# Moving the operands of the three-pass products by 64 bytes in SBUF, on one Trainium2 core

## The chip, the cores and the metric

One core of one Trainium2 chip runs the whole program in one launch. The metric is the device time of one execution in microseconds. Three runs of the kernel before gave 2074.14, 2075.02 and 2082.01 us; the median, 2075.02 us, is what the change is compared with.

## What is computed

A two-layer hybrid network of 256 tokens of width 1024, followed by a second network of one layer, all in float32:

```python
for i in range(DEPTH):                        # DEPTH = 2
    x = x + 0.5 * swiglu(rms_norm(x, ffn1_norm[i]), ...)      # 1024 -> 2816 -> 1024
    h = rms_norm(x, mix_norm[i]); proj = h @ w_in[i]          # SSD scan and attention
    x = x + concat([y_ssd, y_att]) @ w_out[i]
    x = x + 0.5 * swiglu(rms_norm(x, ffn2_norm[i]), ...)
...                                            # second network, on the same 256 tokens
u = modulate(rmsnorm(h, g_norm1)); y = hybrid_mixer(u, ...)   # u @ w_in, conv, gated attention, w_out
u2 = modulate(rmsnorm(h, g_norm2)); y2 = hierarchical_moe(u2) # 32 experts, 2 for each token
```

Nearly all of the time goes into products of 256 rows with weights that are read once from HBM.

## The kernel before

**How a product is made.** TensorE multiplies 128x128 tiles. To keep float32 accuracy at the faster float32r rate, each operand is split into a high part (rounded) and a low part (what is left). A product is then made in three passes by one helper (L818 to L822), which every large stage calls:

```python
def three(dst, wh, wl, mh, ml, start, stop, **kw):
    pe.matmul(dst, wh, ml, start=start, stop=False, **kw)          # L820
    pe.matmul(dst, wl, mh, start=False, stop=False, **kw)          # L821
    return pe.matmul(dst, wh, mh, start=False, stop=stop, **kw)    # L822
```

The first factor is stationary (it is loaded into the array as 128 columns, a LDWEIGHTS in the trace, engine PEld), the second one moves through it (256 or 512 columns of 4 bytes). While one product moves, the stationary tile of the next one is loaded.

**The stages in order of time.** The first network runs four feed-forward stages, f0 to f3: f0 about 14 to 197 us, f1 440 to 633, f2 634 to 820, f3 1062 to 1246 us of the span. In each, `gate_up` makes 48 products of 256 columns for a block of 128 hidden columns (weights `high_b` and `ring_low` stationary, the rows `xhl` moving). `down_turned` (f0 to f2) then makes 24 products of 256 columns (`high_r`, `ring_d_low` stationary, the gated product `hidhl` moving); `down` in f3 makes 12 products of 512 columns with `hidhl` stationary. Between f0 and f1, and between f2 and f3, `ssd_and_projections` makes products with `xhl` moving (the first 8 blocks) and then, in `project`, with `xhl` stationary and the weights moving; `attention_and_out` makes the product with `w_out` row by row (`out_row`, `acc<-...` in the trace). Rows 0 and 1 are plain float32; of the fourteen others, the high parts of the stationary weights lie in `ring_d_low` for eight (rows 4 to 7 and 10 to 13) and in a buffer `in_z` for six (rows 2, 3, 8, 9, 14, 15); the moving operands are `xhl` (high part) and the "low turned rows" in `high_b` (low part, `y_low_of`). One row is 24 products, three for each of 8 output tiles, with the same six operands' buffers.

The second network's input product (`cols_split`, `toks_split`, 1265 to 1470 us) uses `u2h`, in the buffer `u2_rows`, and `u2l`; its `w_out` product (`w_out2`, 1468 to 1486 us) uses `in_rT` and `in_v2` with 512 moving columns. The experts (1500 to 2062 us) gather 64 tokens for each expert; their rows `ue` (also in `u2_rows`) are stationary at L1560 and L1562, `he` (in `hidhl`) at L1586 and L1587, and 512 columns of weights move.

**Who else works there.** ScalarE rounds a weight block to its high part, VectorE subtracts for the low part (L2566, L2572, L3305, L3311), SyncE's queue loads the blocks into rings of four slots. Each engine follows its own written order and waits on semaphores; nothing is scheduled by a planner.

**Where the operands begin.** All of these buffers lie at fixed addresses of one SBUF partition row. In the built program, in bytes past a multiple of 128:

| operand | before | after |
|---|---|---|
| weights: `high_b`, `ring_low`, `high_r`, `ring_d_low`, `in_rT`, `in_v2`, `in_pc` | 0 | 0 |
| `xhl`, as the products read it (all six uses) | 64 | 0 |
| `hidhl`, as the products read it (also `he`) | 64 | 0 |
| `u2h`, `u2l` | 64 | 0 |
| low turned rows (`y_low_of`) | 64 | 0 |
| `in_z` (weights of some rows of `w_out`) | 64 | 64 |
| `ue` (the experts' rows) | 0 | 0 |

Every step from one tile to the next inside these buffers is a multiple of 512 bytes, so the table holds for each tile. The places are set by `SHIFT_X` (an offset in words for each of the six uses of `xhl`), `SHIFT_HID`, `SHIFT_U2` and `Y_LOW`:

```python
hid_at = {f: halves_of(hidhl, SHIFT_HID[f], 2) for f in SHIFT_HID}
rows_at = {u: halves_of(xhl, SHIFT_X[u], KD) for u in SHIFT_X}
u2h = u2_rows[:, SHIFT_U2:SHIFT_U2 + KD * SEQ].rearrange("p (a b) -> p a b", a=KD)
first_ = Y_LOW + (1 - k // KD) * SLOT + k % KD * SEQ          # in y_low_of
```

Of the kernel before, what the change touches and what calls it, by code (L numbers as in the profile page):

```python
# [18 lines left out]
KD = D // P  # L19
# [19 lines left out]
SLOT_D = D  # L39
LOAD = 16  # L40
LINES = 128
SHIFT_X = {0: 0, 1: 32, 2: 0, 3: 0, 4: 32, 5: 0}
SHIFT_HID = {0: 0, 1: 0, 2: 0, 3: 0}
SHIFT_U2 = 48
Y_LOW = 48

C_FFN1, C_MIX, C_FFN2, C_CW, C_CB, C_SSD, C_QN, C_KN = 0, 8, 16, 24, 88, 104, 112, 113
N_COLA = 114
# [90 lines left out]
def two_blocks(nc, d, out):  # L139
# [33 lines left out]
    with ctx:  # L173
# [16 lines left out]
        with nc.sbuf_tensor("pad_v2", [P, rings + A_V2], F32), nc.sbuf_tensor("in_v2", [P, KD, SEQ], F32R) as in_v2, \  # L190
                nc.sbuf_tensor("in_pc", [P, KD, SEQ], F32R) as in_pc, \
                nc.sbuf_tensor("in_rT", [P, KD, SEQ], F32R) as in_rT, \
                nc.sbuf_tensor("pad_osq", [P, A_OSQ - A_RT - KD * SEQ + SHIFT_U2], F32), \
                nc.sbuf_tensor("u2l", [P, KD, SEQ], F32R) as u2l:
# [6 lines left out]
        def beside(to):  # L201

            if to > low_at[0]:
                sb(f"pad{to}", [P, to - low_at[0]])
            low_at[0] = to

        def over(name, shape):
            low_at[0] += int(np.prod(shape))
            return sb(name, [P] + shape, F32R)
# [13 lines left out]
        def halves_of(a, first, k):  # L223
            n = k * SEQ
            return [a[:, first + i * n:first + (i + 1) * n].rearrange("p (k s) -> p k s", k=k) for i in range(2)]

        hidhl = over("hidhl", [2 * 2 * SEQ + LINES])
        beside(A_X)
        xhl = over("xhl", [2 * KD * SEQ + LINES])

        hid_at = {f: halves_of(hidhl, SHIFT_HID[f], 2) for f in SHIFT_HID}
        hidh, hidl = halves_of(hidhl, 0, 2)
        rows_at = {u: halves_of(xhl, SHIFT_X[u], KD) for u in SHIFT_X}
        xh, xl = halves_of(xhl, 0, KD)
        beside(ARENA)
        x = sb("x", [P, NT, D])
        x_rows = x[:, :, :]
# [119 lines left out]
        modt = arena[:, 0:2 * P]  # L357
        u2h = u2_rows[:, SHIFT_U2:SHIFT_U2 + KD * SEQ].rearrange("p (a b) -> p a b", a=KD)
        osq = q2k2
# [200 lines left out]
        def bank_of(m):  # L560
            return misc[:, m % 4, :]
# [111 lines left out]
        def y_low_of(k):  # L673

            first_ = Y_LOW + (1 - k // KD) * SLOT + k % KD * SEQ
            return high_b[:, :, :].rearrange("p a b -> p (a b)")[:, first_:first_ + SEQ]
# [1786 lines left out]
        def _(dve):  # L2463
# [434 lines left out]
            def attention(l):  # L2898
                m0 = FILL["att", l]

                def values_low(q):
                    dve.wait_ge(y_high, 7 * l + 3 + q + 1)
                    m = m0 + AF["Y", q]
                    first_ = Y_LOW + 2 * q * SEQ
                    dve.tensor_tensor(high_b[:, :, :].rearrange("p a b -> p (a b)")[:, first_:first_ + 2 * SEQ], bank_of(m),
# [656 lines left out]
```

## Time and profile before

| | |
|---|---|
| median of three runs | 2075.02 us |
| span of the profiled execution | 2074.6 us |
| TensorE busy (PE) | 2039.4 us, 98% of the span |
| weight loads (PEld) | 1891.6 us, 91% |
| VectorE (DVE) | 1695.1 us, 82% |
| ScalarE (ACT) | 1223.3 us, 59% |

How to read it: the profile is of one execution, and what is compared later is its span of 2074.6 us, which is 0.4 us under the median of the runs. Consecutive products overlap in the records: each has a duration of 276 ns or more, but the next one starts some 113 to 118 ns later. What a product costs the engine is therefore the distance from its start to the next start. In a stretch without a stop that is the stretch's length divided by the number of products in it; since every product that touches the stretch is counted, about 2.4 of them (a duration divided by a distance) have to be taken off the count.

### The profile page before, as it was taken

To read this page: it belongs to the slowest core of one execution; us is meant where nothing else is said; L and a number is where in the kernel's file an instruction comes from. 1 tells how busy PE (TensorE), PEld (TensorE's weight loads), DVE (VectorE), ACT (ScalarE), POOL (GpSimd) and SP (SyncE) were. 2 spreads that over 40 slices of the span, in tenths; PEclk is the share of its full clock that TensorE was granted. 3 is DMA by queue.
4 is the path that set the end of the run, shared out by engine and by line. 5 is a ranking of instruction groups with operands and counts; after the bars stand their busy time and mean duration, and the time that the engine had idled before them with its cause. 6 is when DMAs were issued, how large, how long until landed. Compare 5 with 4: busy or idle time off the path is not lost. (4 is left out here: it accounts for less than half of the span.)

```text
span 2074.6 us, 37951 instructions
## 1 busy us (share of the span) xinstructions
PE 2039.4 (98%) x14911; PEld 1891.6 (91%) x14911; DVE 1695.1 (82%) x2106; ACT 1223.3 (59%) x1535; POOL 481.8 (23%) x254
## 2 busy tenths in 40 slices
PE   9999999999999999999999999999999999999997
PEld 9999999999999999999999999999877777777775
DVE  6787868668677887868667767998799999999998
ACT  5335565654334444565654336444478888888886
POOL 4994000007941992000008920000000000000000
PEclk9999999999999999999999999999999999999999
DMA  9775554257765774544257754445669999999994
GB/s 267 270 253 182 164 162 148 97 170 236 253 225 184 257 258 161 177 151 160 82 173 244 262 173 146 129 142 177 240 262 370 370 375 367 372 367 369 368 373 189
DMA packets 239229, 483.74 MB, mean 233 GB/s; under 512 B 10644, under 2 KB 179008, under 8 KB 222752
## 3 DMA queue, kind: packets, MB, share of 16 engines
q1 hardware_dynamic: 227168, 444.11, 61.1%
q0 software_dynamic: 11360, 37.21, 5.4%
q8 instruction: 65, 1.06, 0.2%
q10 hardware_dynamic: 608, 1.12, 0.2%
q14 instruction: 28, 0.23, 0.0%
HBM read 481.31 MB, written 1.09 MB: 233 GB/s over the span
## 5 line engine op out<-in xcount | busy, mean ns | idle before, releaser
L821 PE MATMUL misc<-xhl,ring_low 128*128 128x256 f32 x1568 | 437.3, 279 | 0.0
L820 PE MATMUL misc<-xhl,high_b 128*128 128x256 f32 x1376 | 384.9, 280 | 0.0
L822 PE MATMUL misc<-xhl,high_b 128*128 128x256 f32 x1376 | 383.7, 279 | 0.0
L821 PEld LDWEIGHTS misc<-xhl,ring_low 128*128 128x128 f32 x1568 | 294.7, 188 | 0.8
L3305 DVE TENSOR_TENSOR ring_low<-ring,high_b 128x2048 fp32r<-128x2048 f32 x128 | 287.0, 2283 | 0.6 <-issue 0.6
L2566 DVE TENSOR_TENSOR ring_low<-ring,high_b 128x2048 fp32r<-128x2048 f32 x92 | 252.2, 2780 | 12.6 <-ACT high_b L1919 12.3
L820 PEld LDWEIGHTS misc<-xhl,high_b 128*128 128x128 f32 x1376 | 259.5, 189 | 0.9
L822 PEld LDWEIGHTS misc<-xhl,high_b 128*128 128x128 f32 x1376 | 260.0, 189 | 0.0
L2279 ACT ACTIVATE high_b<-ring 128x2048 fp32r<-128x2048 f32 x124 | 235.7, 1914 | 34.1 <-DMA ring<-in_w_dram 33.3
L1807 POOL TENSOR_SCALAR arena<-arena,cact 128x1024 f32<-128x1024 f32 x56 | 223.3, 3987 | 5.7 <-DMA arena<-in_w_ada_dram 2.4
L1951 ACT ACTIVATE misc<-arena 128x256 f32<-128x256 f32 x66 | 25.7, 389 | 309.4 <-DVE arena L2618 309.4
L1560 PE MATMUL misc<-high_b,u_rows 128*128 128x512 f32 x512 | 204.0, 399 | 1.9 <-DVE u_rows L3348 1.2
L1562 PE MATMUL misc<-ring_low,u_rows 128*128 128x512 f32 x512 | 199.8, 390 | 0.0
L1919 ACT ACTIVATE high_b<-ring 128x2048 fp32r<-128x2048 f32 x92 | 170.9, 1902 | 5.9 <-DMA ring<-in_ffn_w_up_dram 5.9
L1804 POOL TENSOR_SCALAR arena<-arena,cact 128x1024 f32<-128x1024 f32 x4 | 15.9, 3975 | 615.6 <-DVE hidhl L2593 607.7
L820 PE MATMUL acc<-hidhl,high_r 128*128 128x256 f32 x528 | 148.5, 281 | 0.9 <-DVE ring_d_low L2572 0.7
L3311 DVE TENSOR_TENSOR ring_d_low<-ring_d,high_r 128x1024 fp32r<-128x1024 f32 x128 | 147.9, 1214 | 0.5
L822 PE MATMUL acc<-hidhl,high_r 128*128 128x256 f32 x528 | 147.6, 280 | 0.0
L821 PE MATMUL acc<-hidhl,ring_d_low 128*128 128x256 f32 x528 | 147.6, 280 | 0.0
L820 PE MATMUL misc<-ring_low,xhl 128*128 128x256 f32 x512 | 145.8, 285 | 1.3 <-DVE arena L2792 1.3
L2284 ACT ACTIVATE high_r<-ring_d 128x1024 fp32r<-128x1024 f32 x128 | 129.3, 1051 | 9.6 <-DMA ring_d<-in_w_dram 8.5
L1560 PEld LDWEIGHTS misc<-high_b,u_rows 128*128 128x128 f32 x512 | 96.0, 188 | 35.7 <-DVE ring_low L3305 11.0
(494 smaller groups left out, 5559.1 us busy)
## 6 DMA issues: line engine op xcount, KB each, us to landing
ring<-in_w_dram SPq DMA_DIRECT2D x128, 1024.0 KB, 7.7
ring<-in_w_in_dram SPq DMA_DIRECT2D x72, 1024.0 KB, 5.4
ring_d<-in_w_dram SPq DMA_DIRECT2D x128, 512.0 KB, 4.9
ring<-in_ffn_w_gate_dram SPq DMA_DIRECT2D x44, 1024.0 KB, 5.4
ring<-in_ffn_w_up_dram SPq DMA_DIRECT2D x44, 1024.0 KB, 9.0
ring_d<-in_ffn_w_down_dram SPq DMA_DIRECT2D x88, 512.0 KB, 7.0
arena<-in_w_ada_dram POOLq DMA_DIRECT2D x48, 512.0 KB, 4.9
ring<-in_w_out_dram SPq DMA_DIRECT2D x20, 1024.0 KB, 4.9
```

The lines of the kernel that those rows point to most:

```text
L820: pe.matmul(dst, wh, ml, start=start, stop=False, **kw)
L821: pe.matmul(dst, wl, mh, start=False, stop=False, **kw)
L822: return pe.matmul(dst, wh, mh, start=False, stop=stop, **kw)
L1560: pe.matmul(b, ue[:, k, half, :], expert_part(high_b, x)[:, kk, :], start=(k == 0), stop=False)
L1562: mm = pe.matmul(b, ue[:, k, half, :], expert_part(ring_low, x)[:, kk, :], start=False, stop=(k == KD - 1))
L1807: pool.tensor_scalar(row, row, cact[:, k:k + 1], None, ALU.mult).then_inc(pool_step, 1)
L1919: act.activation(high_b[:, s, :], ring[:, s, :], ACT.Copy).then_inc(high_in[s], 1)
L2279: act.activation(high_b[:, s, :], ring[:, s, :], ACT.Copy).then_inc(high_in[s], 1)
L2284: act.activation(high_r[:, s, :], ring_d[:, s, :], ACT.Copy).then_inc(high_in_d[s], 1)
L2566: dve.tensor_tensor(ring_low[:, s, :], ring[:, s, :], high_b[:, s, :].bitcast(F32), ALU.subtract)\
L3305: dve.tensor_tensor(ring_low[:, s, :], ring[:, s, :], high_b[:, s, :].bitcast(F32), ALU.subtract)\
L3311: dve.tensor_tensor(ring_d_low[:, s, :], ring_d[:, s, :], high_r[:, s, :].bitcast(F32), ALU.subtract).then_inc(low_in_d[s], 1)
```

## The change

Four tables of offsets and two lines that use them are edited. No instruction is added, removed or moved on any engine, no wait changes, and no size changes: the same instructions read and write at other addresses.

```diff
-SHIFT_X = {0: 0, 1: 32, 2: 0, 3: 0, 4: 32, 5: 0}
-SHIFT_HID = {0: 0, 1: 0, 2: 0, 3: 0}
-SHIFT_U2 = 48
-Y_LOW = 48
+SHIFT_X = {0: 16, 1: 16, 2: 16, 3: 16, 4: 16, 5: 16}
+SHIFT_HID = {0: 16, 1: 16, 2: 16, 3: 16}
+SHIFT_U2 = 32
+Y_LOW = 32
...
         hid_at = {f: halves_of(hidhl, SHIFT_HID[f], 2) for f in SHIFT_HID}
-        hidh, hidl = halves_of(hidhl, 0, 2)
+        hidh, hidl = halves_of(hidhl, SHIFT_HID[0], 2)
         rows_at = {u: halves_of(xhl, SHIFT_X[u], KD) for u in SHIFT_X}
-        xh, xl = halves_of(xhl, 0, KD)
+        xh, xl = halves_of(xhl, 16, KD)
```

16 words are 64 bytes. `xhl` moves 64 bytes up (for uses 1 and 4, which stood 128 bytes higher, 64 bytes down), `hidhl` 64 bytes up, `u2h`, `u2l` and the low turned rows 64 bytes down.

## Rows read from the trace of the kernel before

**Rows 1.** The page: span, busy time of the engines, granted clock in 40 slices.

```profile
span 2074.6 us, 37951 instructions
...
PE 2039.4 (98%) x14911; PEld 1891.6 (91%) x14911; DVE 1695.1 (82%) x2106; ACT 1223.3 (59%) x1535; POOL 481.8 (23%) x254
...
PEclk9999999999999999999999999999999999999999
```

**Rows 2.** Groups by form, 519 to 619 us (f1): names, shape, count, busy us, mean ns.

```profile
L821 PE MATMUL misc<-xhl,ring_low 128*128 128x256 f32 x191 | 53.7, 281 | 0.0
...
L820 PE MATMUL acc<-hidhl,high_r 128*128 128x256 f32 x93 | 26.1, 281 | 0.0
```

**Rows 3.** The first of them, 692 to 771 us (f2).

```profile
L821 PE MATMUL misc<-xhl,ring_low 128*128 128x256 f32 x159 | 43.9, 276 | 0.0
```

**Rows 4.** Eleven stretches: length, PE busy (products touching it), clock, DMA share, GB/s.

```profile
690.00:771.00 81.00, 81.00 (x716) 1.00 0.79 261
...
sum 313.00, PE 313.00; mean PE 28.45
```

**Rows 5.** Twenty-two other stretches, the same columns.

```profile
15.00:197.00 182.00, 182.00 (x1548) 1.00 0.76 241
...
sum 655.00, PE 653.63; mean PE 29.71
```

**Rows 6.** Timeline of TensorE in f1: start us, duration us, line, names [idle before].

```profile
514.96 0.28 PE L822 MATMUL misc<-xhl,high_b 128*128 128x256 f32 x1
515.68 0.35 PE L820 MATMUL acc<-hidhl,high_r 128*128 128x256 f32 x1 [0.44 <-DVE ring_d_low L2572]
515.87 0.28 PE L821 MATMUL acc<-hidhl,ring_d_low 128*128 128x256 f32 x1
```

**Rows 7.** Line L820 alone in two windows: PE busy (count), PEld busy (count).

```profile
14.00:1246.00 1232.00, 833.65 (x2916) 550.31 (x2916) 1.00 0.60 195
1246.00:1468.00 222.00, 119.61 (x422) 79.24 (x422) 0.99 0.50 160
```

**Rows 8.** Groups by form, 1081 to 1245 us (f3), then that stretch's window.

```profile
L820 PE MATMUL misc<-xhl,high_b 128*128 128x256 f32 x319 | 88.3, 277 | 0.0
...
1081.00:1245.00 164.00, 164.00 (x1200) 1.00 0.69 230
```

**Rows 9.** Products of 512 columns: a window; groups by form of the whole span.

```profile
1469.50:1485.00 15.50, 15.50 (x70) 1.00 0.54 193
...
L1562 PE MATMUL misc<-ring_low,u_rows 128*128 128x512 f32 x512 | 199.8, 390 | 0.0
...
L1587 PE MATMUL misc<-high_r,hidhl 128*128 128x512 f32 x256 | 100.4, 392 | 0.0
```

**Rows 10.** Rows of w_out, groups by form of the whole span.

```profile
L822 PE MATMUL acc<-xhl,ring_d_low 128*128 128x256 f32 x128 | 35.6, 278 | 0.0
...
L822 PE MATMUL acc<-xhl,in_z 128*128 128x256 f32 x96 | 27.0, 281 | 0.0
```

**Rows 11.** One unbroken run of w_out's rows, 1026.6 to 1029.2 us, by form.

```profile
L822 PE MATMUL acc<-xhl,in_z 128*128 128x256 f32 x4 | 1.1, 282 | 0.0
...
L822 PE MATMUL acc<-xhl,ring_d_low 128*128 128x256 f32 x4 | 1.1, 277 | 0.0
```

**Rows 12.** Timeline of TensorE at one start of in_z rows.

```profile
997.48 0.28 PE L821 MATMUL acc<-xhl,ring_low 128*128 128x256 f32 x1
...
997.84 0.28 PE L821 MATMUL acc<-xhl,ring_low 128*128 128x256 f32 x1
```

**Rows 13.** Stages f0 and experts: PE, PEld, DVE, ACT, POOL busy, clock, DMA share.

```profile
14.00:197.00 183.00, 182.78 (x1552) 182.67 (x1552) 143.45 (x137) 74.35 (x76) 134.59 (x88) 1.00 0.76 241
...
1500.00:2062.00 562.00, 549.88 (x2785) 436.83 (x2784) 546.41 (x542) 474.86 (x535) 0.00 (x0) 1.00 0.90 347
```

**Rows 14.** Weight loads by form, 519 to 619 us, and the same line 692 to 771 us.

```profile
L820 PEld LDWEIGHTS misc<-xhl,high_b 128*128 128x128 f32 x191 | 36.7, 192 | 0.0
...
L820 PEld LDWEIGHTS misc<-xhl,high_b 128*128 128x128 f32 x159 | 29.8, 188 | 0.0
```

## The prediction

> **What bounds the kernel now.** I read the page first. TensorE is busy for 2039.4 of 2074.6 us and its granted clock stands at 9 tenths or more in every slice [rows 1]: there is no stall to remove, so what counts is how long one product takes. Next come the groups by form in stretches of the timeline, because a mean over the whole span hides what follows. The very same group, L821 with `xhl` moving and `ring_low` stationary, takes 281 ns in 519 to 619 us of f1 and 276 ns in 692 to 771 us of f2 [rows 2, 3]. These durations overlap, so I take distances: 81.00 us hold 716 products, less the 2.4 that stick out, which is 113.5 ns from start to start [rows 4]; 182.00 us hold 1548, less 2.4, which is 117.7 ns [rows 5]. Call them the short and the long pace; they are 4.3 ns apart (rounded edges move this by 0.2). Nothing in the code or the addresses differs between the two stretches. The timeline shows where the pace changes: not while products follow each other (1548 in a row keep it [rows 5]) but behind a stop, such as the 0.44 us that the product at 515.68 us waits for `ring_d_low` [rows 6]; before it f1 goes at the short pace, behind it at the long one. So before the change a run of products of 256 columns can go on at either of two paces, and a stop draws one of them.
>
> How much of each: L820 has 2916 and 422 products in the first network and in the second one's input [rows 7]; three lines make 10,014, less 264 with 512 columns in f3, and with the first blocks, which have lines of their own, about 10,000 of 256 columns. Eleven stretches at the short pace add up to 313 us [rows 4], 2,760 products at 113.5 ns. In f3 the mean is 88.3 us for 319, or 276.8 ns [rows 8], so five sixths of some 957 are short, 800. Of `w_out`'s rows from `ring_d_low`, at 278 ns between 276 and 281 [rows 10], six tenths of 384, or 230, are. That is about 3,750 short and 6,250 long ones. (The listed stretches at the long pace alone make 655 us [rows 5], 5,560 products.)
>
> **The change part by part.** No instruction is added or removed and none changes its size; the sum is a number of products by a difference of paces.
>
> *The three-pass products of 256 columns.* Before, in every pure set one operand begins at 0 and the other at 64 bytes past a multiple of 128: weights 0 and rows 64 in the feed-forward stages, the reverse in `project`. After, both begin at 0. No row has 256 float32r columns with both at 0, so I bound it from both sides and look for the nearest rows; there are two, on either side. The first are the products of 512 columns, of which the trace has both cases. With both operands at 0, `w_out2` takes 15.50 us for 70 less 1.7 that stick out, or 226.9 ns, twice the short pace, for the whole run [rows 9]. With `hidhl` stationary at 64, in f3, 164.00 us less 957 products of 256 columns (800 x 113.5 and 157 x 117.7 ns, 109.3 us) leave 54.7 us for 240, or 228 ns [rows 8, 9]; and in the experts L1587, with its stationary rows at 64, lasts 392 ns where L1562, with rows at 0, lasts 390 [rows 9]. The second are the rows of `w_out` whose weights come from `in_z`: there two passes of three (L820, L822) have both operands at 64. They never keep the short pace: all 96 of L822 average 281 ns, against 278 with weights in `ring_d_low` [rows 10], and in one unbroken run that passes from one buffer to the other the first part averages 277 ns and the part from `in_z` 282 [rows 11]; at one start of such a row three distances take 0.36 us, 120 ns each [rows 12]. One reading puts all of these in order: what counts is how many operands begin 64 bytes past a multiple of 128. With none the short pace holds, with one it depends on the stop, with two it is lost. The other reading, that the two operands must be 64 bytes apart, fits `in_z` and not the 512 columns. I take the first. Then some 6,250 products gain 4.3 ns each: **-26.9 us**. The `w_out` rows from `in_z`, which itself is not moved, go from two operands at 64 to one, as the other rows had; I leave their 288 products at the long pace: **+1.2 us** of that gain not had. The other end: 3,750 products lose 4.3 ns, +16.1 us, or, if all go at 120 ns, 3,750 x 6.5 + 6,250 x 2.3 = +38.8 us.
>
> *The products of 512 columns.* Moving `hidhl` gives back 1.1 ns (228 less 226.9) for each of 264: **-0.3 us**. In the experts, 512 x 2 ns is 1.0 us, but that stage has VectorE busy for 546.41 of 562.00 us [rows 13], so the gain is covered by the splitting of the weights; I take nothing, with -1.0 us as the end.
>
> *The writers of the moved rows* on ScalarE and VectorE, and GpSimd's clearing: I take nothing. In f0 VectorE is busy for 143.45 of 183.00 us and ScalarE for 74.35 [rows 13]; that slack is the cover. At the short pace f0 takes 6.6 us less (1,546 x 4.3), 176 us; were every VectorE operation there a tenth longer at its new address, it would be busy for 157.8 us and still be covered. The DMA engines, at 0.76 of their time in f0 and 0.79 where the pace is short [rows 4, 5], have room for it too.
>
> **Sum.** 2074.6 - 26.9 + 1.2 - 0.3 = 2048.6 us of span; with the 0.4 us by which the median lies above it, **2049 us**, 1.3% faster.
>
> **The rivals.** *The two operands get in each other's way when they begin at the same place (slower).* Then the short pace exists only while they are 64 bytes apart, the change removes that, and all go at the long one: 2075 + 16.1 - 0.3 = 2091 us. For it speaks that only rows with operands 64 bytes apart are seen short at 256 columns, and `in_z` [rows 10, 11]; against it `w_out2` [rows 9]. It is decided by one number, the mean of L821 in f0: 276 or 281. Chance 0.21.
>
> *The place within 128 bytes doesn't matter.* Both paces stay as they are and the stops draw anew. f0 alone, one unbroken draw, is worth 6.6 us, so a few draws make some 10 us either way: 2065 to 2085, centre 2075. For it speaks that the pace changes at stops with all addresses equal [rows 2, 3, 6]; against it `in_z` [rows 10, 11] and the 512 columns [rows 9]. The Trainium skill would have it so: "TensorE: Matmul & The Clock Gate", section "Step-by-step: what each phase is for", says that the array has two independent read ports, so that loading the next weights takes no read bandwidth from the running product, and "SBUF — State Buffer", section "Specifications (TRN2)", gives lines of 16 bytes, of which 64 and 128 are both multiples. By these pages the change is worth 0 and the time stays at 2075. The trace agrees only in part: the load beside the product also has two durations, 192 and 188 ns, in the stretches at the long and the short pace [rows 14]. Chance 0.22.
>
> *A pace longer still.* As in the first rival, but without even the rest that the pass from `ring_low` gives: 120 ns throughout, 2075 + 38.8 - 0.3 = 2113 us. For it speaks [rows 12], against it that `in_z`'s rows go back to 281 ns after their first three products. Chance 0.13.
>
> **How the numbers follow.** Forecast 0.44, all long 0.21, no effect 0.22, longer still 0.13. The forecast's own range is 2045 us (the `in_z` rows short too, the experts' 1.0 us had, 0.2 ns of rounding for 6,250) to 2056 (a quarter of the gain lost, if stops leave some runs at the long pace). The whole range runs from 2045 to 2096 us (all long, with 5 us for the rounded counts): outside are the case of 120 ns, 0.13, and little else. About 0.5%, 10.4 us, is what a measurement of this kernel can tell from no change. Faster by more than that are the forecast and a small part of the redraw: 0.48. Slower are the two rivals with longer paces and as small a part: 0.36. Within it: 0.16.
>
> **What would show it right or wrong.** Right: L820 to L822 with 256 columns at 276 ns in all of f0 to f3, some 1,600 products in 182 us of f0 where there are 1548; f3's L820 at 276 throughout, the `in_z` rows alone at 281; the experts' stage unchanged at 562 us. Wrong: a long stretch at 281 ns with both operands at 0 ends the claim that the place alone gives the short pace; a stretch at 281 beside another at 276 means that stops still draw; a mean above 283 means the longest pace. VectorE or a transfer as releaser of long waits in f0 to f3 would mean that the sum over products misses something.

## The result: about 1.5% slower, and nearly every product of 256 columns at a third pace

The changed kernel takes 2108.91 us (median of four runs, 2108.37 to 2109.28) against 2078.52 us for the kernel before, whose fourth run, 2082.89, moves its median up from 2075.02. The ratio of the two medians is 1.0146; the estimate over all these runs is 1.0157, with a 95% interval of 1.0134 to 1.0179. The forecast was 2049 us, faster. The profiled execution has a span of 2107.1 us, 32.5 us more than before. The page first: its span and the busy time of the engines.

```profile
span 2107.1 us, 37951 instructions
...
PE 2071.3 (98%) x14911; PEld 1923.7 (91%) x14911; DVE 1693.4 (80%) x2106; ACT 1223.2 (58%) x1535; POOL 479.3 (23%) x254
```

The counts are those of [rows 1], the share of TensorE too: the same products, most of them longer. Then the two stretches that stood for the long and the short pace in [rows 5] and [rows 4], with the columns PE, PEld, DVE, ACT, POOL busy (count), clock, DMA share, GB/s:

```profile
15.00:197.00 182.00, 182.00 (x1520) 182.00 (x1519) 136.31 (x132) 73.02 (x74) 134.45 (x88) 1.00 0.75 240
...
690.00:771.00 81.00, 81.00 (x678) 81.00 (x677) 64.11 (x57) 28.28 (x27) 76.47 (x32) 1.00 0.75 250
```

f0 now holds 1520 products in 182 us where it held 1548. Less the 2.4 that stick out, that is 119.9 ns from start to start. f2 holds 678 in 81 us where it held 716, again 119.9 ns. The clock is full in both, and neither waits. Both old paces are gone, and the stretches no longer differ. The groups by form of 519 to 619 us, which answer to [rows 2], and the weight loads of that stretch, which answer to [rows 14]:

```profile
L821 PE MATMUL misc<-xhl,ring_low 128*128 128x256 f32 x187 | 52.9, 283 | 0.0
...
L820 PE MATMUL acc<-hidhl,high_r 128*128 128x256 f32 x91 | 25.8, 283 | 0.0
```

```profile
L821 PEld LDWEIGHTS misc<-xhl,ring_low 128*128 128x128 f32 x188 | 36.1, 192 | 0.0
L820 PEld LDWEIGHTS misc<-xhl,high_b 128*128 128x128 f32 x188 | 36.1, 192 | 0.0
```

From 692 to 771 us the group of [rows 3] stands at 283 ns too:

```profile
L821 PE MATMUL misc<-xhl,ring_low 128*128 128x256 f32 x148 | 41.9, 283 | 0.0
```

So a product lasts 283 ns where it lasted 276 or 281, and its load takes 192 ns in every pass. [rows 14] showed L820 alone; in the kernel before, the load of L821 in 519 to 619 us, beside the long pace, lasts 188 ns, as all three do beside the short one:

```profile
L821 PEld LDWEIGHTS misc<-xhl,ring_low 128*128 128x128 f32 x191 | 35.8, 188 | 0.0
```

Groups by form of the whole span, for the operands that the prediction spoke of ([rows 9, 10]) and for the second network's input:

```profile
L1562 PE MATMUL misc<-ring_low,u_rows 128*128 128x512 f32 x512 | 199.9, 390 | 0.0
...
L1587 PE MATMUL misc<-high_r,hidhl 128*128 128x512 f32 x256 | 100.0, 391 | 0.0
L821 PE MATMUL misc<-u_rows,ring_low 128*128 128x256 f32 x352 | 99.0, 281 | 0.0
...
L822 PE MATMUL acc<-xhl,ring_d_low 128*128 128x256 f32 x128 | 35.9, 281 | 0.0
...
L822 PE MATMUL acc<-xhl,in_z 128*128 128x256 f32 x96 | 26.8, 279 | 0.0
```

The experts' L1587 gains 1 ns of 392, the second network's L821 loses 3 of 278, `w_out` from `ring_d_low` loses 3 of 278 and from `in_z`, which did not move, gains 2 of 281.

**Where the 32.5 us are.** I took the distance from start to start of every product of 256 columns out of both traces, left out those behind a stop, and grouped them. Columns with `xhl` or u2's rows moving: 119.59 ns on average against 115.86, 5,998 products, +22.4 us. Products with `xhl` or u2's rows stationary: 119.76 against 116.21, 1,694, +6.0. The down products of f0 to f2: 119.99 against 116.57, 1,580, +5.4. `w_out`: +0.6. That makes 34.4 us; the distances that are left out, at the stops and in products of other sizes, come to 1.9 us less than before. Inside f3 the mean is 119.84 ns, though products of 512 columns sit between the others.

### The profile page after: what moved, and what is told of

It is laid out like the page before. It is cut to its first block and busy times, and to the rows that moved or that the text cites. A ratio compares the mean times of both kernels' runs of the same rounds, so it can differ in the third digit from the quotient of the medians.

```text
span 2107.1 us, 37951 instructions
## 1 busy us (share of the span) xinstructions
PE 2071.3 (98%) x14911; PEld 1923.7 (91%) x14911; DVE 1693.4 (80%) x2106; ACT 1223.2 (58%) x1535; POOL 479.3 (23%) x254
## 5 line engine op out<-in xcount | busy, mean ns | idle before, releaser
L821 PE MATMUL misc<-xhl,ring_low 128*128 128x256 f32 x1568 | 443.7, 283 | 0.0
L820 PE MATMUL misc<-xhl,high_b 128*128 128x256 f32 x1376 | 390.2, 284 | 0.0
L822 PE MATMUL misc<-xhl,high_b 128*128 128x256 f32 x1376 | 389.4, 283 | 0.0
L821 PEld LDWEIGHTS misc<-xhl,ring_low 128*128 128x128 f32 x1568 | 300.9, 192 | 0.8
L820 PEld LDWEIGHTS misc<-xhl,high_b 128*128 128x128 f32 x1376 | 264.0, 192 | 0.8
L822 PEld LDWEIGHTS misc<-xhl,high_b 128*128 128x128 f32 x1376 | 264.0, 192 | 0.0
L1807 POOL TENSOR_SCALAR arena<-arena,cact 128x1024 f32<-128x1024 f32 x56 | 216.4, 3864 | 6.6 <-DMA arena<-in_w_ada_dram 2.5
L1804 POOL TENSOR_SCALAR arena<-arena,cact 128x1024 f32<-128x1024 f32 x4 | 15.6, 3898 | 633.3 <-DVE hidhl L2593 624.7
L820 PE MATMUL acc<-hidhl,high_r 128*128 128x256 f32 x528 | 149.8, 284 | 0.0
L822 PE MATMUL acc<-hidhl,high_r 128*128 128x256 f32 x528 | 149.4, 283 | 0.0
L821 PE MATMUL acc<-hidhl,ring_d_low 128*128 128x256 f32 x528 | 149.4, 283 | 0.0
L820 PE MATMUL misc<-ring_low,xhl 128*128 128x256 f32 x512 | 147.7, 288 | 1.1 <-DVE arena L2792 1.1
```

Of the source, the lines that this page charges most:

```text
L1807: pool.tensor_scalar(row, row, cact[:, k:k + 1], None, ALU.mult).then_inc(pool_step, 1)
```

## The experiments

Six kernels ran. The question they had to settle: what decides between 113.3, 117.8 and 120.0 ns, the place of each operand by itself (how many begin 64 bytes past a multiple of 128, as the prediction had it; theory O) or the distance between the two (theory D)? Where the moving operand begins, less where the stationary one begins, modulo 256 bytes, is called **the distance** from here on. Before the change it was 192 in f0 to f3, in `project` and in the second network's input columns, and 64 in the mixers' first column blocks, in `toks_split` and in f3's products of 512 columns; for two of the three passes of the `in_z` rows it was 0. The change made it 0 for nearly all, and 128 for the second network's input and for the low turned rows against `ring_d_low`, which begin at an odd multiple of 128 bytes now.

### The places alone: a bench of products

Nothing is left of the network: one stationary and one moving tile of ones, runs of 48 products behind a stop, for each pair of places.

```python
AT_X = (0, 32, 64, 96, 128, 160, 192, 224)
NARROW = [(0, m) for m in AT_X] + [(64, 64), (64, 128), (64, 0)]   # (stationary, moving)
WIDE = [(0, 0), (0, 64), (0, 128)]
```

> A kernel that leaves the whole network out and writes zeros; it makes only runs of 48 three-pass products of 256 columns (24 of 512), each run behind a stop, twelve runs for each pair of places, with tiles of ones. Stationary rows begin at 0 or 64 bytes, moving rows at 0, 32, 64, ... 224 bytes, past a multiple of 256. Theory D (what counts is the distance between the two operands): stationary 0 with moving 0 and stationary 64 with moving 64 both go at 120.0 ns from start to start, like the changed kernel; 0 with 64, 0 with 192, 64 with 128 and 64 with 0 go at 113.3 or 117.8 ns, drawn by the stop. Theory O (each operand by itself: one that begins 64 bytes past a multiple of 128 lets the short pace be reached): 64 with 64 is at 113.3 or 117.8 ns, not at 120. If distance 128 is like distance 0, the place within 128 bytes decides; if not, the place within 256 does (the second network's input rows, whose distance became 128, show 118 to 119 ns in the changed kernel: I expect the second). For 32, 96, 160 and 224 no theory has a number; a distance that always gives 113.3 would make a faster kernel (2048 us). 512 columns: 226.7 ns at distance 0, 229 at 64.

The decisive runs on the timeline (start us, duration us, line, names; the digits of the names are dropped by the profile, so the runs are told apart by their time). At 169.24 us begins a run with both operands at 64, at 183.29 us one with the stationary operand at 64 and the moving one at 0. Of each the first, the eighth and the last product:

```profile
169.24 0.39 PE L98 MATMUL banks<-x,w 128*128 128x256 f32 x1 [0.67 <-DVE work L83]
...
170.17 0.28 PE L99 MATMUL banks<-x,w 128*128 128x256 f32 x1
...
174.97 0.28 PE L100 MATMUL banks<-x,w 128*128 128x256 f32 x1
...
183.29 0.39 PE L98 MATMUL banks<-x,w 128*128 128x256 f32 x1 [1.20 <-DVE work L83]
...
184.22 0.28 PE L99 MATMUL banks<-x,w 128*128 128x256 f32 x1
...
188.75 0.28 PE L100 MATMUL banks<-x,w 128*128 128x256 f32 x1
```

From the eighth product to the last are 40 distances: 4.80 us in the first run, 120.0 ns; 4.53 us in the second, 113.3 ns. Moving the one operand by 64 bytes does it. Worked out in the same way, from the seventh product on, for all twelve runs of each pair (but for the very first run of the program, which is left out: its mean is 155.7 ns, because its first 21 products go 213 to 214 ns apart):

| stationary, moving | distance | ns from start to start, runs |
|---|---|---|
| 0, 0 | 0 | 119.9 to 120.0, 11 of 11 |
| 64, 64 | 0 | 119.9 to 120.0, 12 of 12 |
| 0, 32 | 32 | 116.7 in 7, 117.8 in 5 |
| 0, 64 | 64 | 113.3 in 2, 117.8 in 10 |
| 64, 128 | 64 | 113.3 in 1, 117.8 in 11 |
| 0, 96 | 96 | 120.0 to 120.1, 12 of 12 |
| 0, 128 | 128 | 118.6 in 9, 120.0 in 3 |
| 0, 160 | 160 | 117.3 in 7, 118.7 in 5 |
| 0, 192 | 192 | 113.3 in 8, 117.8 in 4 |
| 64, 0 | 192 | 113.3 in 8, 117.8 in 4 |
| 0, 224 | 224 | 118.3, 12 of 12 |

Theory O is out: 64 with 64 costs what 0 with 0 costs. Theory D holds: pairs of equal distance have equal paces wherever they lie, and the distance counts modulo 256 (64 and 192 are alike modulo 128 and not in their draws: 3 short runs of 24 against 16 of 24). With 512 columns the order of the three distances tried is another: 226.7 to 228.2 ns at distance 0, 228.7 to 229.1 at 64, 232.0 to 233.6 at 128.

### Finer steps, and what a run keeps from its first products

The second bench has names without digits: `still` is stationary at 0, the moving tensor has the name of its distance. L77 are runs of 48 products at one distance; the other lines shown are the last 120 of a run of 144 at distance 192 whose first 24 products (the lead) had another distance.

```python
base, count = "oneninetytwo", 144
first, every = (n, 1) if n >= 0 else (-3 * n, 3)     # ("all", 24, "zero"), ("by_c", 24, "ninetysix"), ...
```

> A kernel that leaves the whole network out and writes zeros, with the stationary tile always at 0 past a multiple of 256 bytes. First, runs of 48 products for fourteen distances between the moving and the stationary operand (zero, 32, ... 224 bytes, and steps of 8 between 160 and 224), eight runs each. Theory D (the distance sets the pace): 120 at 0 and 96, 117.8 or 113.3 at 192 and 64, as in the bench before; near 192 (184 and 200) either the same as 192 (then the place counts in blocks of 32 or 64 bytes) or something between. Second, runs of 144 products at distance 192 with another distance for the first ones. Theory S (what a run keeps is a phase that its first products leave behind): a lead of 24 at distance 0 is followed by 113.3 ns in nearly every run, where a plain run draws it in about half; three, one, or every third product of the first 24 may do as well. Rival: the lead changes nothing, and all variants draw 113.3 in about half of their runs.

Groups by form of the whole span. First the pure runs, busy us and mean ns of 384 products (eight runs with their starts):

```profile
L77 PE MATMUL banks<-twohundred,still 128*128 128x256 f32 x384 | 48.2, 285 | 7.0 <-DVE work L70 7.0
L77 PE MATMUL banks<-oneeightyfour,still 128*128 128x256 f32 x384 | 48.2, 285 | 7.2 <-DVE work L70 7.2
...
L77 PE MATMUL banks<-ninetysix,still 128*128 128x256 f32 x384 | 48.1, 284 | 6.5 <-DVE work L70 6.5
...
L77 PE MATMUL banks<-sixtyfour,still 128*128 128x256 f32 x384 | 47.2, 282 | 6.5 <-DVE work L70 6.5
...
L77 PE MATMUL banks<-oneninetytwo,still 128*128 128x256 f32 x384 | 46.0, 279 | 6.0 <-DVE work L70 6.0
```

192 is a narrow place: 184 and 200, eight bytes to either side, cost as much as 96. By the starts, 184 and 200 are at 120.0 ns, 176 at 119.3, 208 at 119.2, 216 at 120.2 to 121.7; 192 has 113.3 in seven runs of eight. No other distance ever showed 113.3 but 64. Then the runs with a lead, in the same view; L86 had a lead at distance 0, L107 at 96, L110 at 128, L101 at 32, L116 at 224, L104 at 64:

```profile
L104 PE MATMUL banks<-oneninetytwo,still 128*128 128x256 f32 x960 | 113.8, 281 | 0.0
L116 PE MATMUL banks<-oneninetytwo,still 128*128 128x256 f32 x960 | 113.4, 280 | 0.0
...
L101 PE MATMUL banks<-oneninetytwo,still 128*128 128x256 f32 x960 | 111.3, 278 | 0.0
L110 PE MATMUL banks<-oneninetytwo,still 128*128 128x256 f32 x960 | 110.3, 277 | 0.0
L86 PE MATMUL banks<-oneninetytwo,still 128*128 128x256 f32 x960 | 110.3, 277 | 0.0
L107 PE MATMUL banks<-oneninetytwo,still 128*128 128x256 f32 x960 | 110.2, 277 | 0.0
```

Each line is eight runs of 120 of the same products at the same places, and they differ by what ran before. A run of 120 is 119 distances and one duration: 110.3 / 8 - 0.28 = 13.51 us, 113.5 ns, behind a lead at 0; 113.8 / 8 - 0.28 = 13.95 us, 117.2 ns, behind a lead at 64. Run by run, a lead of 24 at 0, 96 or 128 is followed by 113.3 ns in 24 runs of 24; without a lead it is 4 of 8 in the same long runs, and 27 of 40 in all runs at 192 of both benches. Behind 64 or 224 it is 3 of 16, behind 32 or 160, 11 of 16. Three products or one at distance 0 (5 and 4 of 8), or every third of the first 24 (4 of 8), can't be told from no lead. So theory S holds as far as this: at 192 the short pace and the long one are both there, and what ran before decides which one a run keeps. That it is a phase between the two operands' reads is a picture of it that no run shows.

### One part alone: x's rows

```diff
-SHIFT_X = {0: 0, 1: 32, 2: 0, 3: 0, 4: 32, 5: 0}
+SHIFT_X = {0: 16, 1: 16, 2: 16, 3: 16, 4: 16, 5: 16}
...
-        xh, xl = halves_of(xhl, 0, KD)
+        xh, xl = halves_of(xhl, 16, KD)
```

> Only x's rows (SHIFT_X) are moved, as in the change; the gated product, u2's rows and the low turned rows stay where they were. Theory D: all products with xhl of distance 0 go at 120.0 ns (f0 to f3 gate and up, the mixers' input products), the down products with hidhl (1,320 of 256 columns) stay at 113.3 or 117.8, and the second network's input stays at 113.3 or 117.8; about 7,700 of some 10,000 products are concerned, so the time is some 25 us above the kernel before, 2096 to 2104 us. Theory O: the same for xhl. If the cost came from hidhl or u2 alone, xhl's products would stay at 113.3 or 117.8 and the time within 10 us of before.

2094.21 us in its one run, beside 2078.49 for the kernel before: 2 us under the expected stretch. The span is 2092.4 us, 17.8 above before. Groups by form, 50 to 150 us (f0), of the kernel before and then of this one:

```profile
L822 PE MATMUL misc<-xhl,high_b 128*128 128x256 f32 x188 | 52.8, 281 | 0.0
L820 PE MATMUL acc<-hidhl,high_r 128*128 128x256 f32 x96 | 27.0, 281 | 0.0
```

```profile
L822 PE MATMUL misc<-xhl,high_b 128*128 128x256 f32 x188 | 53.1, 283 | 0.0
...
L820 PE MATMUL acc<-hidhl,high_r 128*128 128x256 f32 x96 | 26.6, 277 | 0.0
```

In one unbroken stretch the products with `xhl`, now at distance 0, last 283 ns and the down products with `hidhl`, still at 192, last 277, where both lasted 281 before. By the starts the down products of f0 to f2 fall from 116.57 to 114.26 ns: 61 of their 65 whole blocks of 24 are at the short pace, where 18 were before. They were expected at either pace. That nearly all come out short behind products at distance 0 is the lead of the second bench, seen in the kernel; it is worth 3.6 us, more than the 2 us by which the time stays under the expectation.

### Another part alone: the gated product

```diff
-SHIFT_HID = {0: 0, 1: 0, 2: 0, 3: 0}
+SHIFT_HID = {0: 16, 1: 16, 2: 16, 3: 0}
```

> Only the gated product of f0 to f2 is moved to distance 0; x's rows, u2's rows, the low turned rows and f3 stay as before. Theory D alone (a price for each product by its own distance): the 24 down products of each block go at 120 ns instead of 116.6 on average, 1,320 of them + 4 us, gate and up as before, so 2079 to 2083 against 2075 to 2078. Theory S: behind the down products at 120 the 48 gate and up products of the next block fall to 113.3 ns in nearly every block of f0 to f2 (where before their mean was 116.5), some 3,000 products by 3.2 ns, so f0 to f2 gain 9.5 us and lose 4.5: 2069 to 2074 us, faster than before though one part of the change is in it.

2072.66 us (median of ten, 2070.12 to 2078.19) against 2076.74: 0.9981, interval 0.9968 to 0.9994, a little faster, and within the 2069 to 2074 us that theory S expected. The same view as above:

```profile
L820 PE MATMUL misc<-xhl,high_b 128*128 128x256 f32 x192 | 53.1, 277 | 0.0
...
L820 PE MATMUL acc<-hidhl,high_r 128*128 128x256 f32 x98 | 27.6, 282 | 0.0
```

The mirror image: the down products lose, and behind them the 48 gate and up products of each block, which nothing touched, go at the short pace: 60 of 62 whole blocks of 48 in f0 to f2, where 18 were before. Each part of the change moves the pace of what it left alone; with both at distance 0, nothing of f0 to f2 is left at 192 to profit. So the parts don't add up: +17.8 us and -4.6 us of span for these two, and some 4 us for u2's rows, which neither moves, against 32.5 us for all.

### The other side of the 256 bytes

All moved operands stay 64 bytes past a multiple of 128, but the distance is turned from 192 to 64 (and from 64 to 192 in the mixers' first blocks and in `toks_split`); f3's `hidhl` stays where it was.

```diff
-SHIFT_X = {0: 0, 1: 32, 2: 0, 3: 0, 4: 32, 5: 0}
-SHIFT_HID = {0: 0, 1: 0, 2: 0, 3: 0}
-SHIFT_U2 = 48
-Y_LOW = 48
+SHIFT_X = {0: 32, 1: 0, 2: 32, 3: 32, 4: 0, 5: 32}
+SHIFT_HID = {0: 32, 1: 32, 2: 32, 3: 0}
+SHIFT_U2 = 16
+Y_LOW = 16
...
-        xh, xl = halves_of(xhl, 0, KD)
+        xh, xl = halves_of(xhl, 32, KD)
```

> Every moved operand stays 64 bytes past a multiple of 128, as in the kernel before, but on the other side of its multiple of 256: where the moving operand stood 192 bytes past the stationary one it now stands 64 past it (x's rows, the gated product of f0 to f2, u2's rows for the columns, the turned rows; x's rows in the mixers go the other way, so that `project` has 64 and the first seven column blocks 192). Theory D with the whole distance modulo 256: at 64 the bench drew 113.3 ns in 1 run of 8 to 12 where 192 drew it in half or more, so most stretches go at 117.8 ns: 2084 to 2094 us. Theory O, or the distance modulo 128 only: nothing changes but the draws, 2068 to 2084 us.

2092.11 us (2089.40 to 2092.61) against 2078.93: 1.0060, interval 1.0041 to 1.0079, within the expected 2084 to 2094 us. By the starts the down products average 117.78 ns and the columns 117.55: the long pace nearly everywhere, as the bench's 3 short runs of 24 at distance 64 had it. In 692 to 771 us of f2, where the group of [rows 3] stood at 276 ns, it now stands at 279:

```profile
L821 PE MATMUL misc<-xhl,ring_low 128*128 128x256 f32 x149 | 41.6, 279 | 0.0
```

A table of places modulo 128 can't tell this kernel from the one before.

### A version made from it: a lead in every fourth block

As before, but the gated product of every fourth hidden block of f0 to f2 is written 64 bytes further on, so that its 24 down products have distance 0 and all others stay at 192. To make room the other tiles of `hidhl` move too, by multiples of 256 bytes.

```diff
+LEAD = (1, 2)
...
+        def hid_tile(f, m, c):
+            q = m % 2
+            if f == 2 * DEPTH - 1:
+                return [a[:, q, :] for a in hid_at[f]]
+            to = 16 if q == 0 and c % 4 in LEAD else 0
+            return [hidhl[:, to + first:to + first + SEQ] for first in ((0, 576), (320, 896))[q]]
...                                            # VectorE and TensorE take these tiles
```

> As before, but in f0 to f2 the gated product of every fourth hidden block is written 64 bytes further on, so that its 24 down products have distance 0; all else stays at 192. Theory S: those 24 of 288 products go at 120 ns and leave the phase behind from which the other 264 run at 113.3 until the next stop: mean 113.9 ns in f0 to f2. Before, the means were 117.8, 116.4 and 116.5 in the profiled execution, so the gain is 1,580 x (3.9 + 2.5 + 2.6) = 14 us, from its 2074.6: 2058 to 2066 us, faster than both kernels and with less spread between runs. Rival, no phase left behind: 24 of 288 products cost 2 to 6 ns more, + 0.5 to + 1 us, 2074 to 2080 us.

2072.20 us (median of nine, 2066.88 to 2075.09) against 2078.93: 0.9961, interval 0.9948 to 0.9975. It beats both kernels, by about half of what was expected (2058 to 2066 us); the rival's 2074 to 2080 us, with no phase left behind, did not come either, and the spread of 8 us is not the smaller one that was expected. The profiled execution is the slowest of the nine, 2075.09 us. The window of f0, and then the waits of TensorE from 440 to 830 us (what it waited for: us in total, times, longest us):

```profile
15.00:197.00 182.00, 181.35 (x1575) 180.65 (x1574) 144.83 (x140) 76.95 (x84) 130.95 (x89) 1.00 0.78 248
```

```profile
PE acc L830 <- DVE ring_d_low L2581: 0.9, 3, 0.4
PE misc L902 <- ACT xhl L1890: 0.3, 1, 0.3
```

1575 products where there were 1548. Every lead inside f0 to f2 is followed by 113.3 ns, but a stop draws anew (five of six inside these stages the long pace), and it then takes until the next lead to get back: over the profiled f0 to f2 the mean is about 114.8 ns, not 113.9. f2 ends 6.4 us earlier than before. Behind f3 this execution gives 3.9 us of it back, most of it for a reason that is not the operands' places. These are the same 65 products at the start of the second network, before and in this kernel, with the columns PE busy (count), clock, DMA share, GB/s:

```profile
1257.20:1268.00 10.80, 10.34 (x65) 0.98 0.02 4
```

```profile
1250.67:1264.50 13.83, 13.37 (x65) 0.76 0.02 4
```

They take 3.03 us longer, at a mean granted clock of 0.76 against 0.98. In both executions it fell behind small products of 1 to 128 columns, and in this one again behind a wait of 0.46 us. From 1261 to 1264 us it stands at 0.50 (the 1.2 GHz level), and the input's products start 213 ns apart there. About 0.8 us more comes from long draws of the input's products up to 1290 us.

## Why the prediction was wrong, step by step

**What bounds the kernel**: right. Engines, counts and the mean clock are as before, no stall longer than 0.7 us stands in f0 to f3, and the time moved by the number of products times the difference of their paces (34.4 us by the starts, 32.5 of span).

**Two paces, drawn by stops**: right as far as it went, and the benches show both at one distance with no other engine at work. But a stop is not the only thing that sets the pace: products at another distance do it too, with no stop between (x_only, hid_only). The runs of the kernel before spread over 2072.35 to 2083.30 us and the changed kernel's four over 0.9 us, which fits a distance, 0, at which the benches show one pace only.

**"What counts is how many operands begin 64 bytes past a multiple of 128"**: this is the step that failed. The runs put the distance modulo 256 in its place: with both operands at 0 the bench has 119.9 to 120.0 ns, where the short pace was forecast, and with both at 64 the same. The rows I had fitted both readings but for the 512-column products, and there I took over their order: they do go best at distance 0 of the three tried (226.7 to 228.2 ns in the bench). At 256 columns 0 is among the worst distances and 192 the best. A row for another length of product was no evidence for this length. The `in_z` rows, which have 256 columns, were the nearest, and [rows 11, 12] showed it: the lost short pace and the 120 ns at the start are distance 0 in two passes of three. The table of places itself hid it, since it gave them modulo 128.

**The terms.** Instead of -26.9 us the products of 256 columns gave +34.4. The last rival, a pace longer still, had the mechanism of the distance and the price of 38.8 us; less was paid because the second network's input came to distance 128, where the bench has 118.6 ns, and because some products behind a stop or between others don't reach 120. The first rival said that the same place is slower, which is so, but its price was too small: its deciding number, the mean of L821 in f0, came at 283 ns, neither 276 nor 281. That the other side of the 256 bytes gives its 2091 us (2092.1) is another mechanism with the same pace. The +1.2 us for `in_z` did not come: its rows got 2 ns shorter, as two passes left distance 0 and one came to it. The -0.3 us for f3's 512 columns did not show: 229.03 ns after against 229.19 before, for short runs of 12 between products at 120. The experts' stage gave nothing back, as foreseen, though L1587 got one ns shorter. From its first product to the last it took 1.9 us longer in the profiled execution; in that of lead, where its operands did not move, it took 1.6 us longer, so what the change does there can't be told. That the moved rows' writers cost nothing: their engines released no long wait in f0 to f3.

**The place doesn't matter**, the rival by the Trainium skill's rule. The Trainium skill, "TensorE: Matmul & The Clock Gate", section "Step-by-step: what each phase is for", has a port of its own for the moving operand and one for the weights, so that loading takes no bandwidth from the running product. The bench disagrees with what I drew from it: with no other engine at work while a run lasts, the same two streams go at 113.3 or 120.0 ns by their distance alone, and here the measurement decides. The two durations of the load, 192 and 188 ns, that the prediction read from [rows 14] hold for one pass of three: at the long pace it is L820 in 519 to 619 us and L822 in 30 to 130 us, and the two others have 188 ns at both old paces. What in the memory lies behind it all, the runs don't show.

**The range** of 2045 to 2096 us left out just the case that came, to which I had given 0.13.

## What to carry to other kernels

Where TensorE is full, look at the time from start to start within one group, not at the mean duration: three paces within 6% were hidden under 276, 281 and 283 ns. If a group has two, list where the moving and the stationary operand begin, take the difference modulo 256 bytes, and measure that difference for products of the very same length; "aligned" is not a direction. And a few products at a bad place can pay, if the ones behind them then keep the shorter pace.

## What the runs showed of the hardware

- Of fourteen distances tried, 256 float32r columns go at 113.3 ns only at 192 and, seldom, at 64 (4 runs of 32), and eight bytes off 192 it is 120.0.
- At 192 a run keeps one of two paces, 113.3 or 117.8 ns; 24 products at distance 0, 96 or 128 made the next ones short in 24 runs of 24, where 27 of 40 were short without. In the kernel before, one weight load of three lasts 192 ns at the long pace and two 188; at the short pace all last 188, at distance 0 all 192. Why the paces have these sizes, no run shows.
- 512 columns prefer distance 0 (226.7 to 228.2 ns) to 64 (228.7 to 229.1) and 128 (232.0 to 233.6); other distances were not tried for them.
- With the granted clock at half, in the lead kernel's 1261 to 1264 us, products of 256 columns start 213 ns apart, where they take 113.3 to 120.0 at the full clock.
